# Dilated attention: whole Q, K and V tiles at every other place instead of half tiles at each

## The diff under test

The two halves of a tile are joined (`part` is None: matmuls 0 to 23), and the call at every odd place returns at once. The places with a tile are the even ones of 0 to 11: two in q = 0 (ahead of turn_p(b), and ahead of value(b+1)), one in q = 1 (ahead of value(b)), two in q = 2, one in q = 3. The waits ahead of a tile are those ahead of its first half before. No other engine's program is changed.

```diff
-                def qk(i, n, part):
-                    if part == 0:
-                        if n < 2:
-
-                            e.wait_ge(v_feat.sem, self.vf + 2 * i + n + 1)
-                        else:
-                            e.wait_ge(rotated.sem, self.r + 4 * i + n - 1)
-                    tile_part(e, self.qk_unit(i), n // 2, n % 2, n % 2, 256, qk_ready, n == 0, part)
-
-                def v(i, n, part):
-
-                    if part == 0:
-                        e.wait_ge(rotated.sem, self.r + 4 * (i - 1) + 2 + n + 1)
-                    tile_part(e, self.v_unit(i), 0, n, n, P, v_ready, n == 0, part)
+                def qk(i, n):
+                    if n < 2:
+
+                        e.wait_ge(v_feat.sem, self.vf + 2 * i + n + 1)
+                    else:
+                        e.wait_ge(rotated.sem, self.r + 4 * i + n - 1)
+                    tile_part(e, self.qk_unit(i), n // 2, n % 2, n % 2, 256, qk_ready, n == 0, None)
+
+                def v(i, n):
+
+                    e.wait_ge(rotated.sem, self.r + 4 * (i - 1) + 2 + n + 1)
+                    tile_part(e, self.v_unit(i), 0, n, n, P, v_ready, n == 0, None)
...
-                    def half_tile(j):
-                        n, part = j // 2, j % 2
+                    def tile(j):
+
+                        n = j // 2
+                        if j % 2:
+                            return
                         if n < 4 and i + 1 < self.N:
-                            qk(i + 1, n, part)
+                            qk(i + 1, n)
                         elif n >= 4 and i + 2 < self.N:
-                            v(i + 2, n - 4, part)
+                            v(i + 2, n - 4)
                     for q in range(4):
                         b = 2 * q
-                        half_tile(3 * q)
+                        tile(3 * q)
                         turn_p(i, b)
                         score(i, b + 2)
-                        half_tile(3 * q + 1)
+                        tile(3 * q + 1)
                         value(i, b)
                         turn_p(i, b + 1)
-                        half_tile(3 * q + 2)
+                        tile(3 * q + 2)
                         value(i, b + 1)
                         score(i, b + 3)
```

## What the kernel has to compute

```python
qs = strided(q * (Dh ** -0.5))
kb = with_prev(strided(k))
vb = with_prev(strided(v))
s = jnp.einsum('brnqhd,brnkhd->brnhqk', qs, kb)
s = jnp.where(mask[None, None, :, None], s, -jnp.inf)
m = jnp.max(s, axis=-1, keepdims=True)
p = jnp.exp(s - m)
den = jnp.sum(p, axis=-1)
lse = m[..., 0] + jnp.log(den)
o = jnp.einsum('brnhqk,brnkhd->brnqhd', p, vb)
o = o / jnp.swapaxes(den, -1, -2)[..., None]
```

## The kernel as it stood

| what | value |
|---|---|
| median of 3 runs | 3806.06 us (3801.81 to 3808.69) |
| the profiled execution | 3805.56 us |
| its span | 3803.7 us |
| PE (TensorE matmul) busy | 3594.0 us, 94% |
| DVE (VectorE) busy | 1584.7 us, 42% |
| ACT (ScalarE) busy | 928.9 us, 24% |
| POOL (GpSimd) busy | 1055.7 us, 28% |

### One profiled run, no edit

The page is one execution under the profiler, slowest core; times in us unless marked ns, Lnnn a source line. Parts: engine busy times, 40 slices in busy tenths (PEclk is TensorE's granted clock), DMA queues, the critical chain, the costliest instruction groups (busy, mean ns, idle before and its releaser), DMA issues.

```text
span 3803.7 us, 45147 instructions
## 1 busy us (share of the span) xinstructions
PE 3594.0 (94%) x17595; PEld 2984.3 (78%) x17595; DVE 1584.7 (42%) x2619; ACT 928.9 (24%) x1503; POOL 1055.7 (28%) x464
## 2 busy tenths in 40 slices
PE   7798999999998999999989999989799999999999
PEld 6587887788876888888768888878688778888887
DVE  5884535123226433333555555547312222222224
ACT  4122212322224111111233333334221131111112
POOL 1552010222322433333323333322122222322221
PEclk9899999999998999999989999979899999999999
DMA  4132000222131111111221111113221211111111
GB/s 130 44 77 73 12 29 1 83 72 66 50 110 72 56 47 53 44 55 44 78 72 45 32 45 45 51 55 104 89 66 61 89 50 45 49 51 44 55 44 55
DMA packets 187694, 222.74 MB, mean 59 GB/s; under 512 B 19136, under 2 KB 161052, under 8 KB 186796
## 3 DMA queue, kind: packets, MB, share of 16 engines
q1 hardware_dynamic: 172556, 165.70, 14.2%
q10 hardware_dynamic: 11936, 48.76, 3.5%
q0 software_dynamic: 3072, 6.49, 0.5%
HBM read 187.11 MB, written 31.65 MB: 58 GB/s over the span
## 4 chain that ended last, share of the span: by engine, by line
PE 76%; issue 10%; DVE 2%; ACT 1%; POOL 1%; ACTq 0%; DVEq 0%; POOLq 0%
PE ps L267 17%; PE ps L294 13%; PE ps L295 13%; PE ps L288 13%; PE ps L312 9%; PE ps L712 4%; PE ps L328 1%; PE ps L2316 1%; PE ps L2301 1%; PE ps L1900 1%; POOL wlo L259 1%; PE ps L1877 1%; PE ps L2284 1%; PE ps L2317 1%; PE ps L2282 1%
## 5 line engine op out<-in xcount | busy, mean ns | idle before, releaser
L259 POOL TENSOR_TENSOR wlo<-raw,whi 128x2048 fp32r<-128x2048 f32 (+1 forms) x162 | 699.2, 4316 | 1882.9 <-ACT whi L251 1882.1
L294 PE MATMUL ps<-h_lo,whi 128*128 128x512 f32 x1984 | 773.9, 390 | 1.4 <-POOL wlo L259 1.4
L295 PE MATMUL ps<-h_hi,wlo 128*128 128x512 f32 x1984 | 773.1, 390 | 0.0
L251 ACT ACTIVATE whi<-raw 128x2048 fp32r<-128x2048 f32 (+1 forms) x162 | 288.5, 1781 | 1098.8 <-PE ps L288 646.1
L288 PE MATMUL ps<-h_hi,whi 128*128 128x512 f32 x1984 | 499.0, 394 | 27.4 <-ACT fr L927 13.9
L288 PEld LDWEIGHTS ps<-h_hi,whi 128*128 128x128 f32 x1984 | 376.6, 190 | 108.3 <-issue 17.7
L294 PEld LDWEIGHTS ps<-h_lo,whi 128*128 128x128 f32 x1984 | 373.9, 188 | 80.4 <-POOL wlo L259 2.6
L295 PEld LDWEIGHTS ps<-h_hi,wlo 128*128 128x128 f32 x1984 | 373.6, 188 | 77.6
L1036 DVE TENSOR_TENSOR big<-big,ps 128x512 f32<-128x512 f32 x432 | 296.2, 687 | 253.0 <-PE ps L267 252.8
L267 PE MATMUL ps<-whi,f_hi 128*128 128x512 f32 x864 | 337.7, 391 | 6.5 <-DVE big L1036 6.5
L267 PE MATMUL ps<-whi,f_lo 128*128 128x512 f32 x864 | 337.5, 391 | 0.0
(11 more groups left out here) (327 smaller groups left out, 5320.4 us busy)
## 6 DMA issues: line engine op xcount, KB each, us to landing
raw<-in_w_in_dram SPq DMA_DIRECT2D x32, 1024.0 KB, 5.4
raw<-in_w_ff_dram SPq DMA_DIRECT2D x32, 1024.0 KB, 5.3
raw<-in_w_in_dram SPq DMA_DIRECT2D x49, 512.0 KB, 4.3
raw<-in_w_ffn_gate_dram SPq DMA_DIRECT2D x11, 1024.0 KB, 5.4
raw<-in_w_ffn_up_dram SPq DMA_DIRECT2D x11, 1024.0 KB, 5.3
raw<-in_w_ffn_down_dram SPq DMA_DIRECT2D x11, 1024.0 KB, 4.8
yt<-y_keep ACTq DMA_DIRECT2D x20, 512.0 KB, 4.3
raw<-in_w_out_dram SPq DMA_DIRECT2D x8, 1024.0 KB, 5.0
```

The lines of the kernel that those rows point to most:

```text
L251: nc.scalar.activation(whi[c % 2][:, 0:cols], raw[c % 2][:, 0:cols], ACT.Copy).then_inc(s_hi.sem, 1)
L259: nc.gpsimd.tensor_tensor(wlo[c % 2][:, 0:cols], raw[c % 2][:, 0:cols], whi[c % 2][:, 0:cols].bitcast(F32), ALU.subtract).then_inc(s_lo.se ...
L294: nc.tensor.matmul(ps[:, bank + n, :], w(0, k, m * P, P), src[1][:, k, sl], start=False, stop=False)
L295: last = nc.tensor.matmul(ps[:, bank + n, :], w(1, k, m * P, P), src[0][:, k, sl], start=False, stop=k == ks - 1)
```

## Measured

The edit cost 3.4% of the run time.

The changed kernel takes 3933.58 us (median; 3926.22 to 3941.1) against 3803.93 us for the kernel before on the same chips (four runs of each): ratio 1.0341, 95% interval 1.0316 to 1.0366. It is 3.4% slower, about twice the loss that was forecast.

The account below looks back on a forecast made before the run. TensorE was taken to set the Dilated stage's pace. Idle of 2.75 + 3.0 + 1.0 = 6.75 us a pass, about 69 us over eleven passes, less perhaps 6 us for unbroken tiles, gave 3868 us, range 3844 to 3892.

Parts of the forecast that it names:

- the clock: TensorE's granted clock: more idle could lower it; given no term of its own, only allowed for by the range's upper end, 3892 us.
- TensorE sets the pace: Dilated stage: TensorE is busy 98.33 of 100 us at full granted clock, so idle time opened there adds to the end.
- 2.75 us more idle time opens ahead of q = 1's first turn_p: Second emptied place: turn_p waits for VectorE's low part of V, and the longer tile ahead cannot help; 2.75 us more idle.
- about 1.5 us open at each place between turn_p and value: Emptied places in q = 1 and q = 3: about 1.5 us idle each, near 1 us where a block has one chunk.
- 0.4 to 0.6 us open at each place between score and value: Emptied places in q = 0 and q = 2: score covers most of the wait for PTL, leaving 0.4 to 0.6 us each.
- the place ahead of q = 3's turn_p is free: Emptied place in q = 3: no idle, since turn_p's inputs are long done and the whole tile later still covers ScalarE.
- about 69 us of idle time: Sum over the emptied places: 6.75 us for a pass, about 69 us over eleven passes, the narrower last ones cheaper.
- unbroken tiles save perhaps 6 us: Joined tiles on TensorE: perhaps 0.1 us saved at each of 66 switches, 6 us.
- The strongest way to the other side: Chains shorten as rotations start earlier, emptied places cost nearly nothing, saved switches remain: about 3798 us; chance of faster 0.05.

## Review

### Why the prediction was wrong in its size

The kernel became slower, as forecast, but by 129.65 us (3803.93 to 3933.58 us) where 62 us had been forecast, outside the range of 3844 to 3892 us.

The main cause: the emptied places bared chains of ScalarE and VectorE on which TensorE then waited, 65.8 us more in all, and with the waits TensorE's granted clock fell again and again from 2.4 to 1.2 GHz, so that the same matmuls took 61.0 us longer. The changed kernel with most of the waits filled with 388 matmuls that nobody reads took 3878.71 us, 54.9 us less; the stage's mean granted clock was 0.99 in place of 0.90, and all matmuls but the added ones were busy for 3593.5 us, as in the kernel before (3594.0).

The step that failed is the clock: the sum of the prediction had no term for it and left it to the upper end of the range, which had room for 24 us. Measured, it was 61.0 us, as large as the idle time itself. The steps one by one:

- That TensorE sets the pace, so that idle time opened there is added to the end: right. The last value of the Dilated stage came 126.2 us later, the sum of added waits and longer matmuls being 126.8 us.
- That 2.75 us more idle time opens ahead of q = 1's first turn_p, since its chain begins just before the emptied place: right. The wait went from 0.83 to 3.59 us, 2.76 us more.
- That about 1.5 us open at each place between turn_p and value, near 1 us where a block has one chunk (128 keys in place of 256): right. The waits are 1.41 us as a rule, 0.93 us in q = 1 of the last passes, and up to 1.80 us in q = 3.
- That 0.4 to 0.6 us open at each place between score and value: right in part. The waits are 0.63 us with two chunks, 0.28 us with one.
- That the place ahead of q = 3's turn_p is free, as the whole tile behind it still covers ScalarE: right, and the condition counts. With that place emptied and the later tile left in halves, ten passes waited 0.91 to 1.64 us at the value behind it.
- That this makes about 69 us of idle time: 65.8 us were measured.
- That the upper end of the range allows for a lower clock: this is the step that failed. A hint of it stood in the kernel before, whose last pass has no tiles to fill its waits. Two stretches of it by busy time, the second with that last pass, have granted clocks of 1.00 and 0.69:

```profile
2400.00:2500.00 100.00, 99.27 (x572) 82.78 (x571) 55.06 (x120) 37.23 (x107) 34.38 (x31) 1.00 0.16 49
2500.00:2560.00 60.00, 45.44 (x240) 37.27 (x239) 30.11 (x71) 18.60 (x67) 16.12 (x19) 0.69 0.11 35
```

- That unbroken tiles save perhaps 6 us: no run shows this saving apart, and the sum of waits and longer matmuls accounts for nearly all of the loss without it.
- The strongest way to the other side, that the chains shorten once rotations start earlier: the one behind the longest wait did not. From turn_v to the turn_p behind it the time is 4.25 us in both kernels.

Each part of the change costs on its own. In the kernel before, the place ahead of q = 1's turn_p emptied alone gave 3859.49 us (56.0 us more), the two between turn_p and value 3864.62 us (61.2 us more), the other three 3829.49 us (26.0 us more). The first two are nearly alike in added idle time, 29.6 us in eleven waits and 27.2 us in twenty-one, and both cost about twice that, because both lower the clock (stage means of 0.94 and 0.95). The third added 19.4 us in waits of 0.28 to 1.64 us and TensorE was busy only 5.7 us longer; its stage mean stayed at 1.00. So the length of a wait alone does not tell whether the clock falls; what else decides stays open.

### What to carry to other kernels

Where independent work fills the gaps of a chain that crosses engines, small pieces, one for each wait, were worth more here: the same work in half as many pieces of twice the size left waits open and cost 3.4%. Before a filler is moved, time the chain that it hides, from the instruction that starts it to the one that waits. Where TensorE is the limit and its clock is at full, an idle microsecond that a change opens can cost about two: one for the wait, and one for the matmuls at half clock behind it. Here it was 1.97 for the whole change (129.65 us for 65.8 us of added waits) and 1.3 to 2.3 for its parts, so it is a size to reckon with and not a rule.

### What the runs showed of the hardware that was not expected

Waits of 1.41 us were followed by half clock: with only the places between turn_p and value emptied the granted clock was 0.50 from 2070 to 2074 us, after 1.00 up to 2066 us. It did not happen at each such wait: one pass later the same wait was followed by 1.00. With only the place ahead of q = 1's turn_p emptied, each of the ten waits of 3.10 to 3.59 us had half clock behind it (0.50 from 2056 to 2060 us, for one); the eleventh, of 2.16 us, had 1.00 from 2552 to 2556 us. In the changed kernel eight tile matmuls took 3.78 us behind such a wait, in place of the 2.11 us at full clock.

The Trainium skill, "TensorE: Matmul & The Clock Gate", section "A second HAM failure mode: psum-queue depth-cycling", tells of a kernel whose TensorE pauses briefly and often between groups of matmuls, so that its clock swings between the two levels and throughput is lost. This case's trace agrees: the mean granted clock of the stage went from 1.00 to 0.90 with waits of 0.28 to 3.59 us between its matmuls.

Matmuls that compute nothing of use made the changed kernel faster: 388 of them, busy for 54.1 us, brought it from 3933.58 to 3878.71 us. It was still slower than the kernel before, at 3803.46 us.
